# Tail and embedding with tokens on partitions, embedding behind the first gathered rows

## The diff under test

It puts H0 into space of its own, so no ring buffer waits for it, and adds it by matmul behind the fifth row; the first row now starts the accumulation. The embedding product is made with tokens on partitions (two halves of the features fill 128 partitions), a quarter behind each of the first four rows, and both queries of the next heads stand ahead of the first row. The tail keeps tokens on partitions throughout: the sigmoid reads the gate product from its bank with the row scale, GpSimd copies h into the same layout, VectorE sums the squares as it makes them, and a one-column matmul adds the two halves. The final gain is spread by matmul to that layout in the last round. In the head, the last tile of attention values is computed before the attention scores instead of after them.

```diff
...
 FOUND = TOPK // 2
 
 
-RING, DIAGS, H_ROW = 6, 4, 3
+RING, DIAGS = 6, 4
 
 PARTED = 2
...
-    H0, H = at("h_mixed", [P, D], a + 8 * KB * H_ROW), at("h", [P, D], a + 8 * KB)
+    H = at("h", [P, D], a + 8 * KB)
...
-    Z = [at(f"ple_gate{j}", [P, 2, CHUNK], c + (8 + j) * KB) for j in range(2)]
-    value = at("ple_value_t", [P, ND, CHUNK], c + 12 * KB)
+    Z = at("ple_gate", [P, 4, P], c + 8 * KB)
+    value = at("ple_value", [P, 4, P], c + 12 * KB)
...
     causal = own("causal", [P, CHUNK], I32)
     eps = own("eps", [P, 1])
     gain_t = own("gains_t", [P, 4 * ND])
-    XG = own("own_gained", [P, ND, CHUNK])
+    H0 = at("h_mixed", [P, D], cursor[0])
+    XG, XO = own("own_gained", [P, ND, CHUNK]), own("x_own_gained_t", [P, ND, CHUNK])
 
     GZ, W2 = at("glr_split", [P, SEQ], cursor[0], F32R), at("gate_w2_split", [P, QK_W], cursor[0] + 2 * KB, F32R)
     squares = at("squares", [P, D], cursor[0])
...
+    HD, HS = at("h_halves", [P, 4, P], cursor[0]), at("h_final_squares", [P, 4, P], cursor[0] + 2 * KB)
...
-    final, table_probe = own("final_rstd", [P, CHUNK]), own("table_probe", [P, 1])
+    final, table_probe, sums = own("final_rstd", [P, 1]), own("table_probe", [P, 1]), own("h_final_sums", [P, 4])
     top, idx = own("top", [P, 2, TOPK]), own("top_idx", [P, 2, TOPK], U32)
     cv, cr, ce = own("cand_values", [P, NCAND]), own("cand_rest", [P, NCAND]), own("cand_experts", [P, NCAND])
     best, nbest = own("best", [P, ROUNDS, TOPK]), own("neg_best", [P, ROUNDS])
...
+        [("q_t", 0, half) for half in range(2)]
+    ps = Banks(nc, bank, parts + ["og0", "og1", "gla_o", "pv0", "pv1"] + ["value", "gain_final"])
     early = ["gk0", "gk1", "ak0", "ak1", "ak2", "ak3", "rb", ("av", 0, 0), "glr", "gq", ("av", 0, 1), "z0", "z1", "aq0", "gq_t",
-             ("av", 0, 2), "aq1", "aq0_t", "aq1_t", ("av", 0, 3), ("av", 1, 0), ("av", 1, 1), ("av", 1, 2), "gla_s0", "gla_s1"] + \
-        [("score", h) for h in range(HP)] + [("av", 1, 3), "gla_o", "og0", "og1", ("ax", 0), None] + \
+             ("av", 0, 2), "aq1", "aq0_t", "aq1_t", ("av", 0, 3), ("av", 1, 0), ("av", 1, 1), ("av", 1, 2), ("av", 1, 3), "gla_s0", "gla_s1"] + \
+        [("score", h) for h in range(HP)] + ["gla_o", "og0", "og1", ("ax", 0), None] + \
         [("ax", d) for d in range(1, 4)] + [None] + [("ax", d) for d in range(4, ND)] + [("p_t", h) for h in range(3)] + \
         [None, ("p_t", 3), "pv0", "pv1", "gla_t"]
     ps.plan(early, len(bank))
 
     late = ["wo0", "wo1", "wo2", "wo3", "wo0_t", "wo1_t", "wo2_t", ("wq", 0, 0), ("wq", 0, 1), "wo3_t",
-            ("q_t", 0, 0), ("q_t", 0, 1), ("sc", 0), "gain0", "gain1", "value"]
+            ("q_t", 0, 0), ("q_t", 0, 1), ("sc", 0), "gain0", "gain1"]
     for r in range(1, ROUNDS):
-        late += [("q_t", r, 0), ("q_t", r, 1), ("sc", r)]
-    ps.plan(late + ["g0", "g1", "g2", "g3", "g0_t", "g1_t", "g2_t", "g3_t", "final"], PSUM_RING)
+        late += [("q_t", r, 0), ("q_t", r, 1)] + ["value"] * (r == 1) + [("sc", r)]
+    ps.plan(late + ["gain_final", "g0", "g1", "g2", "g3", "final"], PSUM_RING)
 
 
     s_first, s_x, s_gain, s_rank, s_small = [sem(f"first_loaded{d}") for d in range(ND)], \
...
             sp.wait_ge(*ps.is_full("wo0"))
             unit(LAST)
             for half in range(2):
-                mine = slice(half * ND // 2, (half + 1) * ND // 2)
                 sp.wait_ge(s_out, half + 1)
-                sp.dma_start(out[:, half * SEQ // 2:(half + 1) * SEQ // 2], OT[:, mine, :].rearrange("p d t -> p (d t)"))\
+                sp.dma_start(out[:, half * SEQ // 2:(half + 1) * SEQ // 2],
+                             OT[:, 2 * half:2 * half + 2, :].rearrange("p u n -> p (u n)"))\
                     .then_inc(s_stored, 16)
             sp.wait_ge(s_stored, 32)
 
...
                     pool.wait_ge(*ps.is_full(("wq", 0, 1)))
                 if j < 3 or j % FOUND == 0:
                     pool.wait_ge(s_idx, j + 1 if j < 2 else j // FOUND * FOUND + FOUND)
-                if j == H_ROW:
-                    pool.wait_ge(s_h0_used, 1)
-                    for g in range(2):
-                        pool.wait_ge(*ps.was_read(f"gain{g}"))
                 if j in (4, 5):
                     pool.wait_ge(*ps.is_full(("q_t", 1, j - 4)))
                 elif j >= RING:
...
                         bass.IndirectOffsetOnAxis(ap=last_parts[:, part * PARTED + k:part * PARTED + k + 1], axis=0))\
                         .then_inc(s_row[j % RING] if part else s_last_u[k], 16)
 
-            for d in range(ND):
-                if d % 2 == 0:
-                    pool.wait_ge(s_hf, d // 2 + 1)
-                nc.gpsimd.tensor_scalar(HG[:, d, :], HF[:, d, :], gain_t[:, G_FINAL + d:G_FINAL + d + 1], None, ALU.mult)\
-                    .then_inc(s_hg, 1)
+            pool.wait_ge(*ps.was_read("value"))
+            pool.wait_ge(s_acc_a, 1)
+            pool.wait_ge(s_acc_d, 1)
+            for half in range(2):
+                r = slice(half * CHUNK, (half + 1) * CHUNK)
+                nc.gpsimd.tensor_copy(HD[r], H[r].rearrange("p (u h n) -> p u h n", u=4, h=2)[:, :, half, :]).then_inc(s_hd, 1)
+            pool.wait_ge(*ps.was_read("gain_final"))
+            for k in range(4):
+                pool.wait_ge(s_hf, k + 1)
+                nc.gpsimd.tensor_tensor(HG[:, k, :], HF[:, k, :], GF[:, k, :], ALU.mult).then_inc(s_hg, 1)
 
         @block.tensor
         def _(pe):
...
             fold_t("aq0_t", 1).then_inc(*ps.made("aq0_t"))
             fold_t("aq1_t", 2).then_inc(*ps.made("aq1_t"))
             rows(("av", 0, 3), U_AV, 3)
-            for t in range(3):
+            for t in range(NT):
                 rows(("av", 1, t), U_AV + 1, t)
 
             pe.wait_ge(s_kq, 3)
...
                 mm(o, QH[:, h, :], KH[:, h, :], start=True, stop=False)
                 mm(o, QH[:, h, :], KL[:, h, :], start=False, stop=False)
                 mm(o, QL[:, h, :], KH[:, h, :], start=False, stop=True).then_inc(*ps.made(("score", h)))
-            rows(("av", 1, NT - 1), U_AV + 1, NT - 1)
             halves("og0", U_OG, XG)
             halves("og1", U_OG + 1, XG)
...
                                   start=True, stop=True)
                 last.then_inc(*ps.made(("sc", r)))
 
-            def embed():
-
-                pe.wait_ge(*ps.is_free("value"))
-                for d in range(ND):
-                    for k in range(KE):
-                        last = mm(ps.at("value")[:, d * CHUNK:(d + 1) * CHUNK], w_emb[k][:, d * P:(d + 1) * P], p_t[:, k, :],
-                                  start=(k == 0), stop=(k == KE - 1))
-                last.then_inc(*ps.made("value"))
+            def embed_unit(u):
+
+                for k in range(KE):
+                    for half in range(2):
+                        block = slice((2 * u + half) * P, (2 * u + half + 1) * P)
+                        last = mm(ps.at("value")[half * CHUNK:(half + 1) * CHUNK, u * P:(u + 1) * P], p_t[:, k, :],
+                                  w_emb[k][:, block], start=(k == 0), stop=(k == KE - 1))
+                        if u == 3 and k == KE - 1:
+                            last.then_inc(*ps.made("value"))
+
+            def embed(i):
+
+                if i == 0:
+                    pe.wait_ge(s_emb, 16 * KE)
+                    pe.wait_ge(s_pt_in, 16)
+                    pe.wait_ge(*ps.is_free("value"))
+                embed_unit(i)
 
             def query(r, half, side):
 
...
                               start=True, stop=True)
                 last.then_inc(*ps.made(name))
 
-            for side in range(2):
-                query(1, 0, side)
+            for half in range(2):
+                for side in range(2):
+                    query(1, half, side)
             for g in range(2):
                 pe.wait_ge(s_h0, g + 1)
-                last = mm(acc[g][:], ident[:], H0[:, g * SEQ:(g + 1) * SEQ], start=True, stop=False)
-            last.then_inc(s_h0_used, 1)
-            pe.wait_ge(s_emb, 16 * KE)
-            pe.wait_ge(s_pt_in, 16)
-            embed()
-            for side in range(2):
-                query(1, 1, side)
             for r in range(ROUNDS):
                 for i in range(TOPK):
 
...
                     pe.wait_ge(s_diag, j + 1)
                     for half in range(2):
                         last = mm(acc[half][:], diag[j % DIAGS][:], row[j % RING][:, D + half * SEQ:D + (half + 1) * SEQ],
-                                  start=False, stop=(j == PAIRS - 1))
+                                  start=(j == 0), stop=(j == PAIRS - 1))
                         if half or j == PAIRS - 1:
                             last.then_inc(s_val, 1)
 
+                    if r == ROUNDS - 1 and i == 2:
+                        pe.wait_ge(*ps.is_free("gain_final"))
+                        for u in range(4):
+                            for half in range(2):
+                                c = G_FINAL + 2 * u + half
```

(99 more changed lines are left out.)

5 lines of the change are left out of this document (2 added, 3 removed).

## What the kernel has to compute

```python
def rms_norm(x, g):
    xf = x.astype(jnp.float32)
    y = xf * lax.rsqrt(jnp.mean(xf * xf, axis=-1, keepdims=True) + RMS_EPS)
    return (y * g.astype(jnp.float32)).astype(x.dtype)

def peer_ffn(xn, w_q, subkeys, u_tab, v_tab):
    b, s, d = xn.shape
    xt = xn.reshape(b * s // PEER_BLOCK, PEER_BLOCK, d)

    def block(xb):
        qh = (xb @ w_q).reshape(PEER_BLOCK, PEER_HEADS, 2, PEER_DK // 2)
        sc = jnp.einsum('thpd,hpnd->thpn', qh, subkeys).astype(jnp.float32)
        s1, i1 = lax.top_k(sc[:, :, 0], PEER_TOPK)
        s2, i2 = lax.top_k(sc[:, :, 1], PEER_TOPK)
        comb = (s1[..., :, None] + s2[..., None, :]).reshape(PEER_BLOCK, PEER_HEADS, PEER_TOPK * PEER_TOPK)
        top, pos = lax.top_k(comb, PEER_TOPK)
        e = (jnp.take_along_axis(i1, pos // PEER_TOPK, axis=-1) * N_KEYS
             + jnp.take_along_axis(i2, pos % PEER_TOPK, axis=-1))
        gate = jax.nn.softmax(top, axis=-1)
        act = jnp.einsum('thkd,td->thk', u_tab[e], xb).astype(jnp.float32)
        hid = (gate * jax.nn.gelu(act, approximate=False)).astype(xb.dtype)
        return jnp.einsum('thk,thkd->td', hid, v_tab[e])

    return lax.map(block, xt).reshape(b, s, d)

def reference(x, p, norm_mix, w_in, gla_gate_w2, gla_gate_b, gla_head_norm, rel_bias, w_out,
              norm_ffn, peer_wq, peer_subkeys, peer_u, peer_v, norm_ple, w_ple_gate, w_ple, final_norm):
    h = x
    for i in range(DEPTH):
        hn = rms_norm(h, norm_mix[i])
        proj = hn @ w_in[i]
        gq, gk, gv, glr, gog, aq, ak, av = jnp.split(proj, SPLIT_POINTS, axis=-1)
        o_gla = gla_group(gq, gk, gv, glr, gla_gate_w2[i], gla_gate_b[i], gla_head_norm[i], gog)
        o_att = band_attention(aq, ak, av, rel_bias[i])
        h = h + jnp.concatenate([o_gla, o_att], axis=-1) @ w_out[i]
        h = h + peer_ffn(rms_norm(h, norm_ffn[i]), peer_wq[i], peer_subkeys[i], peer_u[i], peer_v[i])
        gate = jax.nn.sigmoid(rms_norm(h, norm_ple[i]) @ w_ple_gate[i])
        h = h + (p[i] @ w_ple[i]) * gate
    return rms_norm(h, final_norm)
```

## Where the time went without the edit

| what | value |
|---|---|
| median of 3 runs | 358.79 us (358.32 to 359.19) |
| the profiled execution, its own time | 357.61 us |
| its span on the slowest core (core 4) | 355.8 us |
| spans of the eight cores | 354.0 to 355.8 us |
| granted TensorE clock, mean of each core | 0.962 to 0.985 |
| gathers: 64 rows of 1 MB | 67.11 MB of the 104.53 MB moved |
| reciprocal of 128x1 on VectorE, in the tail | 0.17 us |
| GpSimd tensor_scalar of 128x64, in the tail / of 128x320, in the head | 0.498 us / 1.354 us each |

### Its profile

One profiled execution on the slowest core, in us unless ns is written; L12 is line 12 of the kernel. 1 busy time (PEld: TensorE's weight loads), 2 busy tenths in 40 slices (PEclk: granted clock), 3 DMA queues, 4 the chain that ended last, 5 costly groups with the idle time before them and its releaser, 6 DMA issues.

```text
span 355.8 us, 4808 instructions; the slowest of 8 cores (354.0 to 355.8 us)
## 1 busy us (share of the span) xinstructions
PE 296.4 (83%) x1745; PEld 196.2 (55%) x1745; DVE 206.0 (58%) x635; ACT 87.5 (25%) x192; POOL 102.2 (29%) x118
## 2 busy tenths in 40 slices
PE   8999999999998999764788965979956656658994
PEld 6888989988787898321225621327522212224573
DVE  3663448894131394578864578855598655545515
ACT  3665238435111142101200104000104000000063
POOL 8530000900000033533343233452332433224004
PEclk9999999999999999999899999799999999999998
DMA  7999999968999969999999999999999999999500
GB/s 215 304 319 335 264 331 313 303 206 289 304 337 324 314 160 276 336 341 326 337 323 326 328 336 333 336 332 332 337 335 320 326 338 326 336 313 337 169 2 29
DMA packets 17255, 104.53 MB, mean 294 GB/s; under 512 B 2256, under 2 KB 3408, under 8 KB 5968
## 3 DMA queue, kind: packets, MB, share of 16 engines
q0 software_dynamic: 9504, 67.11, 57.0%
q1 hardware_dynamic: 7728, 37.12, 32.9%
HBM read 103.96 MB, written 0.26 MB: 293 GB/s over the span
## 4 chain that ended last, share of the span: by engine, by line
PE 47%; DMA 28%; DVE 16%; ACT 4%; issue 3%; POOL 1%; DVEq 0%; POOLq 0%; ACTq 0%
DMA expert_row<-uv,expert 25%; PE bank L555 9%; PE bank L523 8%; DVE expert_row L1331 6%; PE bank L794 6%; PE bank L630 4%; DMA expert_row<-uv,last_expert_parts 3%; DVE diag L1336 2%; PE bank L511 2%; PE bank L512 2%; PE bank L513 2%; PE bank L743 2%; DVE hit L1309 2%; ACT gelu L1000 1%; PE bank L642 1%
## 5 line engine op out<-in xcount | busy, mean ns | idle before, releaser
L794 PE MATMUL bank<-expert_row,diag 128*128 128x512 f32 x256 | 127.2, 626 | 51.8 <-DVE diag L1336 51.4
L794 PEld LDWEIGHTS bank<-expert_row,diag 128*128 128x128 f32 x256 | 45.5, 195 | 122.7 <-issue 121.7
L483 POOL DMA_INDIRECT expert_row<-uv,expert x62 | 69.1, 1114 | 130.1 <-PE bank L794 109.2
L1331 DVE SCALAR_TENSOR_TENSOR expert_row<-expert_row,xf 128x1024 f32<-128x1024 f32 x64 | 78.3, 1224 | 44.2 <-DMA expert_row<-uv,expert 42.6
L1000 ACT ACTIVATE gelu<-acts 128x1 f32<-128x1 f32 x64 | 13.0, 203 | 168.7 <-DVE expert_row L1331 168.6
L1336 DVE TENSOR_SCALAR diag<-dup,gelu,gate 128x128 f32<-128x128 f32 x64 | 27.0, 421 | 26.8 <-ACT gelu L1000 26.4
L743 PEld LDWEIGHTS bank<-h_gained_t,w_raw 128*128 128x128 f32 x192 | 22.9, 192 | 3.8 <-issue 3.8
L743 PE MATMUL bank<-h_gained_t,w_raw 128*128 128x64 f32 x192 | 22.6, 272 | 0.0
L511 PE MATMUL bank<-w_high,xg_t_high 128*128 128x256 f32 x64 | 18.4, 288 | 0.0
L512 PE MATMUL bank<-w_low,xg_t_high 128*128 128x256 f32 x64 | 18.1, 283 | 0.0
L513 PE MATMUL bank<-w_high,xg_t_low 128*128 128x256 f32 x64 | 18.1, 283 | 0.0
(11 more groups left out here) (233 smaller groups left out, 400.8 us busy)
## 6 DMA issues: line engine op xcount, KB each, us to landing
w_raw<-weights SPq DMA_DIRECT2D x25, 1024.0 KB, 15.0
x_t_first_weights<-first SPq DMA_DIRECT2D x7, 640.0 KB, 12.2
x_rows<-x SPq DMA_DIRECT2D x4, 512.0 KB, 19.8
w_ple<-w_ple SPq DMA_DIRECT2D x2, 512.0 KB, 13.9
keys_t<-keys_t SPq DMA_DIRECT2D x1, 1024.0 KB, 19.3
expert_row<-uv,expert POOLq DMA_INDIRECT x62, 13.5
gains_x_t_first_weights<-first SPq DMA_DIRECT2D x1, 656.0 KB, 4.2
bias<-bias_near SPq DMA_DIRECT2D x1, 384.0 KB, 15.2
```

What stands on the lines that cost most here:

```text
L483: nc.gpsimd.indirect_dma_start(row[j % RING][:], None, ins["uv"], bass.IndirectOffsetOnAxis(ap=expert[:, j:j + 1], axis=0)).then_inc(s_row ...
L794: last = mm(acc[half][:], diag[j % DIAGS][:], row[j % RING][:, D + half * SEQ:D + (half + 1) * SEQ], start=False, stop=(j == PAIRS - 1))
L1331: V_.scalar_tensor_tensor(out=u, in0=u, scalar=1.0, in1=XF[:], op0=ALU.mult, op1=ALU.mult, accum_out=acts[:, j:j + 1]).then_inc(s_dot, 1)
```

## Forecast, written ahead of the run

The DMA engines were taken to set the pace from first gather to last row, with a serial tail behind. 358.8 less 0.9 (gathers) and 2.8 (tail) gave 355.1 us, range 353.3 to 356.8; faster 0.90.

## Measured

Run time went down by 0.71%.

| what | before | after |
|---|---|---|
| median, 16 runs each | 358.25 us | 355.8 us |
| ratio of after to before, 95% interval | | 0.9929 (0.9914 to 0.9945) |
| the profiled execution, its own time | 357.61 us | 354.23 us |
| its span on the slowest core | 355.8 us (core 4) | 352.5 us (core 6) |

The kernel is faster by 0.71%, which is 2.5 us of 358.25 (2.0 to 3.1 us by the interval). Some executions of any of these kernels are several per cent slower, with a lower granted clock on some cores (here one of the sixteen after the change, 366.88 us); the medians contain them and the ratios leave them out, so a ratio can differ a little from the quotient of its two medians.

What follows compares the result with a forecast made beforehand.

Steps and rivals of the forecast that it cites:

- gather term: Start of the gathers: rows leaving 3 to 5 us sooner gain 0.9 us, between 0.5 (idle share) and 2.5 us (full rate).
- the tail: Serial chain at the kernel's end: without transposes and with one-column operations it takes 2.8 us less.
- The gate matmuls: Tail: all 128 without transposes between, at 0.057 us each, end near 347.7 instead of 348.9 us.
- The last sigmoid: Tail: without the last product copy and transpose it starts near 347.8 instead of 349.75 us, 1.9 us sooner.
- the 0.1 us it allowed for GpSimd: Tail: GpSimd's wider gain product may cost 0.1 us back.
- The narrow ending: Tail, one column instead of 64: reciprocal 0.17 instead of 0.55 us, root and output 0.3 us shorter, sum 0.2 us.
- the 0.3 us for root and output: End of the tail: one column instead of 64 shortens root and output by about 0.3 us.
- contrary case: Head and tail: later scores delay mixed values 2.9 us, GpSimd's products end the tail 1 us late; about 359.5 us; slower 0.04.
- transfer work is conserved: Gather stretch: the DMA engines, 0.91 busy before 140 us, were hardly idle, so earlier gathers gain only 0.9 us.
- The value tile ahead of the scores: Head: moves 2.9 us of TensorE work; softmax comes 3 us later, but its transposes follow only 16 us behind: nothing.
- The embedding and h behind the first rows: Start of the gathers: 5.5 us of TensorE work go into its idle time between rows.

## Looking back

### Why the prediction held, and where its gather term failed

The forecast was 3.7 us less, 2.8 of them in the tail and 0.9 at the start of the gathers; measured were 2.5 us less (355.8 against 358.25 us, ratio 0.9929, 0.9914 to 0.9945), inside the range of 353.3 to 356.8 us that was given. The 0.7 us between the 355.1 us of the forecast and the measured time flatter it: it started from 358.8 us, the median of three runs, where the sixteen gave 358.25, and the gain itself was 1.2 us too large.

**The main cause is the tail, and there the reading was right.** With the new tail alone the kernel took 350.75 us against 353.77 us for the kernel before on the same chip, ratio 0.9915, 3.0 us. The time from VectorE's copy of h to the output product is 13.4 to 13.5 us in every trace with the old tail and 10.7 us with the new, 2.7 us less (2.8 forecast; its own terms add up to 2.8 without the 0.1 us it allowed for GpSimd, and to 2.7 with it). The parts:

- The gate matmuls now run without a transpose between them. All 128 took 7.21 us, 0.056 us each, where 0.057 was read from the 104 of before.
- The last sigmoid starts 8.42 us behind the copy of h instead of 10.43 us, 2.0 us sooner (1.9 forecast). With only the copies and transposes put back into the new tail, the 10.43 us came back, the tail took 13.08 us, and the ratio was 0.9989 where the tail without them had 0.9915. They are 2.3 us of the 2.7. A transpose of 128x128 ran 0.33 us on TensorE, but it stood in a serial line of copy (0.37 us), transpose and the waits between them: the four together pushed the end of the gate matmuls from 8.35 to 9.58 us behind the copy of h, and the last one put 0.85 us between that end and the last sigmoid, where 0.07 us are left without it. The Trainium skill, "TensorE: Matmul & The Clock Gate", in the section on the PE-mode transpose, says that such a transpose writes to PSUM and so needs a VectorE copy behind it. Here the copy was ScalarE's and stood ahead of the transpose, and the sigmoid read the bank itself; in this trace copy and waits weigh more than the transpose's own 0.33 us.
- The narrow ending gave 0.7 us by the marks in the two traces (3.02 us from last sigmoid to output product before, 2.32 after; 0.9 forecast). The reciprocal of one column took 0.16 us against 0.55, as read, and up to the end of the sum over partitions it is 0.26 us shorter (0.2 forecast). What fell short is the 0.3 us for root and output: the root gave 0.06 us, and the output product is shorter only behind the mark (0.62 against 0.76 us). ScalarE's table load for the root, 1.28 us and a probe of 0.20 us behind the last sigmoid, ends within 0.1 us of the sum over partitions (348.96 and 348.87 us), so it costs next to nothing yet, but is the next thing in the way. With the transposes in place the same ending gave only 0.34 us, because VectorE's last gate product then ran beside GpSimd's gain product and took 0.54 us instead of 0.29.
- GpSimd's gain products took 0.49 to 0.56 us each, and no engine waited for one; the 1.35 us that the forecast's contrary case put on them did not come. They were not free, though: the second and third of VectorE's four gate products, which began beside one of them, took 0.53 to 0.54 us instead of 0.29, on all eight cores. In the changed kernel that is off the chain that ends last. The 359.5 us of the contrary case is no sum of its terms either: 2.9 and 1 us on top of 355.1 make 359.0, and 359.9 if the 0.9 us of the gathers are not counted.

**The step that failed is the 0.9 us from gathering earlier.** It was put between 0.5 us (the idle share of the DMA engines before 140 us) and 2.5 us (a full rate in place of 260 GB/s; 14 us at 260 GB/s are 10.9 us at 333, so this bound should have been 3.1 us). The gathers of rows 3 to 5 did leave 3 to 5 us sooner, and with this part alone the kernel took 354.52 us against 353.77, ratio 1.0015 (1.0002 to 1.0028), which rules a gain out. With the waits of rows 4 and 5 for the two queries gone as well it took 353.58 against 354.31 us, ratio 0.9983 (0.9967 to 0.9998). The two lie on both sides of 1, at most 0.3% away by their intervals. The first 20 us of the row stream moved 6.06 MB per core with early gathers and 6.05 MB with the old order. The low rate is no gap that a longer queue fills: in the three stretches of 4 us from 132 to 144 us the eight cores moved 287, 286 and 320 GB/s on average with the old order, and on the same chip 276, 300 and 324 with all six rows queued by 134 us, the engines 0.97 to 0.99 busy. What makes it low is open. One run speaks for the start of a stream as such, and not for this place in the kernel: when the gathers were held back until the queue had run dry, the restarted stream was low again, 267 and 288 GB/s from 148 to 156 us, where it otherwise moved 342 and 338.

That transfer work is conserved was argued in the forecast, and it holds in both directions. With the gather of row 3 held back from 134.4 to 141.7 us (mean of eight cores) the queue ran dry, the engines stood still for 6.5 us, and the time from first gather to copy of h grew by 6.65 us (ratio 1.0175). The error was to pay 0.9 us for idle time that was not there: with the old order row 3's gather left 3.9 us before the first three rows were through (134.4 and 138.3 us) and needed 3.1 us to bring data (as measured with the gathers held), so the queue did not run dry; the engines were 0.97 to 1.01 busy from 132 to 144 us. The Trainium skill, "DMA: Bandwidth & Descriptors", in its section on bandwidth, gives each core about 358 GB/s when both cores of one HBM domain stream. By that rule the long stretch, with 331 to 338 GB/s on eight cores at once in these traces, is near its end; the first 16 us of the stream are not, and a longer queue did not bring them nearer.

**The value tile ahead of the scores** was forecast at nothing and was nothing (354.16 against 353.77 us alone, ratio 1.0006, 0.9992 to 1.0019). It brought the weights in about 4 us sooner (1.35 MB less were left to move from 120 to 128 us, at 337 GB/s), and the DMA engines then stood still until the first gather at 125.6 us, which waits for the expert choice on VectorE. **The embedding and h behind the first rows** were forecast to fit in TensorE's idle time; they were run only together with the early gathers, and the ratio of 1.0015 bounds the two together to a loss of 0.3%.

The parts measured singly multiply to 0.9915 x 1.0015 x 1.0006 = 0.9936, within the interval of the whole change (0.9914 to 0.9945).

The time from the first gather to the copy of h was 1.6 us shorter in the one profile after than in the one before (211.09 against 212.69 us). That looks like a gain of the early gathers, and no run bears it out: between kernels run on one chip it was 208.82 us with early gathers and 208.99 with the old order, and on the other chip 209.65 against 208.86. Of the 1.6 us, 0.7 go with the slightly higher rate of the long stretch in that trace (67.11 MB at 331.4 and 332.5 GB/s); the rest is not explained.

### What to carry to other kernels

In a serial tail, take out whole steps of a copy, transpose, wait line by choosing the layout that the next operation can read; here that was 2.3 us of 2.7. Narrowing the operations behind gave 0.3 to 0.7 us, depending on what stood ahead, and a table load now ends level with them. In a stream that the DMA engines pace, an earlier issue is worth about the idle time that it fills: look for stretches where their share falls under 0.9, not for those where the rate is low, and check how near the queue is to running dry, because a later issue beyond that point costs about its full length. Do parts alone on one chip before believing a difference of 1 to 2 us in a long stretch of two single profiles.

### What the runs showed of the hardware

- The same kernel took 358.25 us in one set of runs and 353.77 and 354.31 us in two others on two chips. The rate from 170 to 320 us was 331 GB/s in its trace of the first set, and 336 to 338 GB/s in the traces of the six variants that ran beside the others. 67.11 MB take 202.7 us at 331 GB/s and 199.1 us at 337, 3.6 us of the 4 to 4.5.
- The engines can be 0.97 to 1.00 busy at 295 to 305 GB/s, 30 GB/s and more under the rate that the same kind of transfer has later with the same busy share. A busy share is not a rate. The low rate came at the start of the stream, and again when it restarted behind a dry queue.
- When a queue had run dry, data moved again about 3.1 us behind the start of the gather on GpSimd (mean of eight cores: started at 141.7 us, 6 GB/s moved from 140 to 144 us, engines busy from about 144.9 us). The instruction itself took 1.86 us of that; the gathers behind it took 0.94 us each.
- VectorE's product of two 128x128 tiles took 0.29 us, and 0.53 to 0.54 us when it began beside GpSimd's product of two such tiles and the two overlapped for most of its time; it then ended about 0.15 us behind GpSimd's. Beside GpSimd's products of a 128x64 tile with a column, in the kernel before, it took 0.28 to 0.34 us.
- In the kernel with held gathers TensorE was busy 1.83 of 4 us from 144 to 148 us on its slowest core, and its granted clock was then 0.53 of 2.4 GHz over the next 4 us, near the lower of its two levels (1.2 GHz). No cost of it is seen: the engines that pace the stretch, the DMA engines, were 1.01 busy. The low rate of the same 4 us does not hang on that clock, since from 128 to 136 us, where every trace has a low rate too, the granted clock was 1.00.
